# Layer 1's value projection in blocks between the index scores, and the search's tiles at other steps

**Profiler page.** How to read it: one execution, slowest core, us unless ns; L and a number is a source line. 1 busy time by engine, 2 the same in 40 slices (tenths; PEclk the granted TensorE clock), 3 DMA queues, 4 the chain that set the end, 5 groups by cost and what they waited for, 6 DMA issues and landing times. The chain is left out here.

```text
span 3091.1 us, 44961 instructions
## 1 busy us (share of the span) xinstructions
PE 2917.2 (94%) x17193; PEld 2577.6 (83%) x17193; DVE 1466.1 (47%) x2535; ACT 906.2 (29%) x1802; POOL 420.6 (14%) x682
## 2 busy tenths in 40 slices
PE   7999999989999999999989995997989999999996
PEld 3567567777999999999977795676979999999995
DVE  1023566534644353444464874753274535435354
ACT  1113343221420120212033774764052112012112
POOL 0000000000011111111000232661101111111110
PEclk8999889989999999999989997999999999999998
DMA  9440000011111111111020353102111111111111
GB/s 341 130 151 1 21 8 1 1 48 34 35 43 46 48 41 48 45 45 49 26 94 19 117 171 91 39 8 91 34 35 44 41 53 44 45 48 37 57 37 59
DMA packets 53374, 179.48 MB, mean 58 GB/s; under 512 B 7144, under 2 KB 15912, under 8 KB 48200
## 3 DMA queue, kind: packets, MB, share of 16 engines
q1 hardware_dynamic: 50880, 173.85, 17.2%
q10 hardware_dynamic: 2344, 3.61, 0.6%
HBM read 163.31 MB, written 13.51 MB: 57 GB/s over the span
## 5 line engine op out<-in xcount | busy, mean ns | idle before, releaser
L675 PE MATMUL ps<-t_hh,t_wh 128*128 128x352 f32 x2112 | 682.1, 323 | 3.5 <-DVE t_hl L450 3.5
L675 PE MATMUL ps<-t_hl,t_wh 128*128 128x352 f32 x2112 | 677.1, 321 | 0.0
L675 PE MATMUL ps<-t_hh,t_wlo 128*128 128x352 f32 x2112 | 676.7, 320 | 0.0
L787 DVE TENSOR_TENSOR t_wlo<-t_wraw,t_wh 128x1024 fp32r<-128x1024 f32 (+2 forms) x152 | 164.7, 1085 | 757.3 <-POOL t_wh L652 757.3
L675 PEld LDWEIGHTS ps<-t_hh,t_wh 128*128 128x128 f32 x2112 | 396.2, 188 | 4.8 <-DVE t_hl L450 4.6
L675 PEld LDWEIGHTS ps<-t_hl,t_wh 128*128 128x128 f32 x2112 | 396.8, 188 | 0.2
L675 PEld LDWEIGHTS ps<-t_hh,t_wlo 128*128 128x128 f32 x2112 | 396.0, 188 | 0.0
L761 ACT ACTIVATE t_u<-ps 128x320 f32<-128x320 f32 (+1 forms) x352 | 122.9, 389 | 910.1 <-PE ps L675 852.3
L675 PE MATMUL ps<-t_sh,t_wh 128*128 128x352 f32 x1056 | 341.4, 323 | 2.2 <-DVE t_xT L862 1.8
L675 PE MATMUL ps<-t_sh,t_wlo 128*128 128x352 f32 x1056 | 340.7, 323 | 0.0
L675 PE MATMUL ps<-t_sl,t_wh 128*128 128x352 f32 x1056 | 340.7, 323 | 0.0
(11 more groups left out here) (337 smaller groups left out, 4694.6 us busy)
## 6 DMA issues: line engine op xcount, KB each, us to landing
t_wraw<-in_wfi SPq DMA_DIRECT2D x88, 512.0 KB, 3.8
t_wada<-in_wada SPq DMA_DIRECT2D x32, 1024.0 KB, 6.4
t_bdsa<-in_wada SPq DMA_DIRECT2D x32, 512.0 KB, 6.3
t_wraw<-in_wfo SPq DMA_DIRECT2D x32, 384.0 KB, 3.2
t_wraw<-in_wfo SPq DMA_DIRECT2D x32, 320.0 KB, 2.9
t_bdsa<-in_wo SPq DMA_DIRECT2D x15, 512.0 KB, 8.3
t_xT<-in_xT SPq DMA_DIRECT2D x1, 4224.0 KB, 20.3
x_scratch<-t_xT SPq DMA_DIRECT2D x1, 4224.0 KB, 12.4
```

The costliest lines, as they stand in the source:

```text
L675: mm = nc.tensor.matmul(ps[:, bank, 0:NT], w[:, b, k], x[:, slots[k], cols], start=k == n == 0, stop=k == total - 1 and n == 2)
L787: nc.vector.tensor_tensor(wlo[:, b, 0:k], raw[:, b, 0:k], wh[:, b, 0:k].bitcast(F32), ALU.subtract) \
```

**Old kernel.**

| what | value |
|---|---|
| median of three runs | 3098.93 us |
| the profiled execution: time, span | 3092.91 us, 3091.1 us |
| TensorE (PE) busy | 2917.2 us, 94% of the span |
| VectorE, ScalarE, GpSimd busy | 1466.1, 906.2, 420.6 us |
| mean granted TensorE clock | 0.962 |
| index score matmuls (L2504) | 208 instructions, 1666.1 to 1731 us |
| value matmuls (L2480) | 216 instructions, 1871.3 to 1897 us |
| low half of a weight tile (L2630, VectorE) | 17, mean 1.225 us |
| output of a projection tile (L2571, ScalarE) | 24 to the queries, mean 0.442 us |

**Reference program.**

```python
def dsa_attend(q, qi, wi, k, v, ki, q_pos, k_pos, topk, rel_bias):
    dots = jnp.einsum('bqhd,bkd->bqhk', qi, ki, preferred_element_type=F32)
    score = jnp.einsum('bqhk,bqh->bqk', jax.nn.relu(dots), wi.astype(F32))
    adm = (k_pos[None, :] // CHUNK) <= (q_pos[:, None] // CHUNK)
    score = jnp.where(adm[None], score, NEG_INF)
    _, idx = lax.top_k(score, topk)
    ...
    vg = jax.vmap(lambda t, ii: t[ii])(v, idx)
    ...
def mix_odd(h, pos, past, j, W):
    z = h @ W['w_in_odd'][j]
    q, k, v, qi, ki, wi = split_cols(z, [DSA_HEADS * DSA_HD, DSA_KV_HEADS * DSA_HD, DSA_KV_HEADS * DSA_HD,
                                         IDX_HEADS * IDX_DIM, IDX_DIM, IDX_HEADS])
    ...
```

**Modification.** The two value weight tiles move up to places 5 and 6 of the order. The value pass is cut into its nine row blocks of 24 matmuls; one is issued after index score units 5, 16, 27, up to 93 of 104. VectorE makes the low halves of the two tiles that follow behind the sums of the index scores. The remaining ten tiles are given at steps 3, 6, 10, 13, 16, 20, 23, 26 and 30 of the search and one after its last step.

```diff
 VALUES = 15
-ODD_ORDER = (10, 11, 12, 13, 14, 8, 9, 0, 1, 2, 3, 4, 5, 6, 7, VALUES + 1, VALUES)
+ODD_ORDER = (10, 11, 12, 13, 14, VALUES + 1, VALUES, 8, 9, 0, 1, 2, 3, 4, 5, 6, 7)
 INDEX_TILES = 5
+SEARCH_TILES = INDEX_TILES + 2
 OWN_BANKS = 4
 
...
-TILE_AT = tuple(2 + i * 13 // 5 for i in range(12))
+TILE_AT = tuple((i + 1) * 10 // 3 for i in range(9))
...
+        def base(i):
+
+            return NTOK * i if i <= INDEX_TILES else NTOK * (i - 2) + len(VALUE_BLOCKS)
+
+
+        def between(g):
+
+            b, r = divmod(g, 11)
+            return b if r == 5 and b < 9 else None
...
                     if i == 2:
                         pool.wait_ge(S["ready"], len(ENTRY) - 1)
                     elif i > 2:
-                        pool.wait_ge(S["ready"], NTOK * (i - 1))
+                        pool.wait_ge(S["ready"], base(max(i - 1, SEARCH_TILES) if i >= SEARCH_TILES else i - 1))
...
-                for i in range(INDEX_TILES + 2):
+                for i in range(SEARCH_TILES + 2):
                     high(i)
-                late = INDEX_TILES + 2
+                late = SEARCH_TILES + 2
...
-                def values(i):
-
-
-
-                    pe.wait_ge(S["w_lo"], i + 2)
-                    for t, blocks in enumerate(VALUE_BLOCKS):
-                        n = NTOK * i + t
+                def value_block(b):
+
+                    (t, j), size = divmod(b, 2), P if b < 8 else TS
+                    n = base(INDEX_TILES) + t
+                    if j == 0:
+                        pe.wait_ge(S["w_lo"], SEARCH_TILES)
                         pe.wait_ge(S["moved"], n - OWN_BANKS + 1)
-                        for j, b in enumerate(blocks):
-                            size = P if b < 8 else TS
-                            to = ps[0:size, n % OWN_BANKS, 2 * P * j:2 * P * (j + 1)].rearrange("p (u m) -> p u m", u=2)
-                            for k in range(KT):
-                                for q, (x, w) in enumerate(((hh, wh), (hh, wlo), (hl, wh))):
-                                    mm = nc.tensor.matmul(to, x[:, k, b * P:b * P + size], w[:, :, k],
-                                                          start=k == q == 0, stop=k == KT - 1 and q == 2)
+                    to = ps[0:size, n % OWN_BANKS, 2 * P * j:2 * P * (j + 1)].rearrange("p (u m) -> p u m", u=2)
+                    for k in range(KT):
+                        for q, (x, w) in enumerate(((hh, wh), (hh, wlo), (hl, wh))):
+                            mm = nc.tensor.matmul(to, x[:, k, b * P:b * P + size], w[:, :, k],
+                                                  start=k == q == 0, stop=k == KT - 1 and q == 2)
+                    if b == VALUE_BLOCKS[t][-1]:
                         mm.then_inc(S["ready"], 1)
 
                 def tile(i):
                     pe.wait_ge(S["w_lo"], i + 1)
                     for t in range(NTOK):
-                        n = NTOK * i + t
+                        n = base(i) + t
                         if n >= OWN_BANKS:
                             pe.wait_ge(S["moved"], n - OWN_BANKS + 1)
...
+                        if between(g) is not None:
+                            value_block(between(g))
...
-                    elif i == ODD_TILES - 2:
-                        values(i)
-                    chunk = i - INDEX_TILES
+                    chunk = i - SEARCH_TILES
...
+                        done = between(g - 4)
+                        if done is not None and done in (b[-1] for b in VALUE_BLOCKS):
+                            values(done // 2)
...
-                late = INDEX_TILES
+                late = SEARCH_TILES
                 for step in range(STEPS):
                     sign(step // HALVES, step % HALVES)
                     if step in TILE_AT:
                         tile(late)
-                        if late - INDEX_TILES < len(late_chunks):
-                            late_rows(late - INDEX_TILES)
+                        if late - SEARCH_TILES < len(late_chunks):
+                            late_rows(late - SEARCH_TILES)
                         late += 1
+                for i in range(late, ODD_TILES):
+                    tile(i)
...
+                        if step == HALVES:
+                            rebase()
                         if step in TILE_AT and late < ODD_TILES:
                             low(late)
                             late += 1
-                        if step == HALVES:
-                            rebase()
...
-                for i in range(2, INDEX_TILES + 2):
+                for i in range(2, SEARCH_TILES):
                     low(i)
                 dve.wait_ge(S["wi_moved"], 2)
                 for u, s in enumerate(scored):
                     sums(s)
                     if u < len(find.signed):
                         key(u, s)
+                for i in range(SEARCH_TILES, SEARCH_TILES + 2):
+                    low(i)
```

More of the change, by code:

```diff
@@ L2368, in _ @@
                         sp.dma_start(m.xsave, m.xT[:]).then_inc(S["x_saved"], 16)
-                    if i == INDEX_TILES + 1:
+                    if i == SEARCH_TILES + 1:
                         sp.wait_ge(S["i_ready"], len(units))
-                    chunk = i - INDEX_TILES - 1
+                    chunk = i - SEARCH_TILES - 1
                     if not 0 <= chunk < len(late_chunks):
@@ L2540, in _, with values @@
                     act.dma_start(to, d["c_idx"]).then_inc(S["c_loaded"], 16)
[L2542 to L2547, removed]
+                def values(t):
+                    blocks = VALUE_BLOCKS[t]
+                    n, size = base(INDEX_TILES) + t, P if blocks[0] < 8 else TS
+                    act.wait_ge(S["ready"], n + 1)
+                    src = ps[0:size, n % OWN_BANKS, 0:2 * P * len(blocks)].rearrange("p (a m) -> p a m", a=len(blocks))
+                    nc.scalar.activation(v[0:size, blocks[0]:blocks[-1] + 1], src, ACT.Copy).then_inc(S["moved"], 1)
                 def index_weights():
@@ L2557, in tile @@
                     j = ODD_ORDER[i]
-                    if j >= VALUES:
-                        return values(i) if i == ODD_TILES - 2 else None
                     for t in range(NTOK) if part is None else (part,):
-                        n = NTOK * i + t if part is None else ENTRY.index((i, t))
+                        n = base(i) + t if part is None else ENTRY.index((i, t))
                         act.wait_ge(S["ready"], n + 1)
@@ L2724, in search @@
                 def search():
-                    late, last = INDEX_TILES + 2, [iter(()), iter(())]
+                    late, last = SEARCH_TILES + 2, [iter(()), iter(())]
                     for step in range(STEPS):
```

**After the run.** The edit hardly moved the run time (-0.3%).

The changed kernel takes 3088.23 us (median of seven runs, 3083.56 to 3095.95), the kernel before 3093.83 us in the same comparison (seven runs, 3090.08 to 3102.85). The ratio is 0.997, with a 95% interval of 0.9955 to 0.9984: the change gains 5 to 14 us. The profiled execution took 3085.18 us with a span of 3083.4 us, against 3092.91 and 3091.1 us.

A forecast was written before the change was run, and what follows sets the result against it. VectorE was taken to pace the index scores, then TensorE to be full up to the store; -26 + 4 + 6 + 3 = -13 us from 3098.9 us gave 3086 us, range 3077 to 3096.

The forecast's parts named there:

- What sets the end: Tail before attention: the first store leaves 0.5 us after TensorE's values end, attention starts 31.4 us later; both follow the last moved tile.
- The 26 us removed: TensorE's full stretch behind the index scores: moving the value matmuls out of it takes away 26 us.
- The stretch of the scores: Index scores (65 us) taking in 216 value matmuls: room 32 to 38 us, need 25.7 us, growth 4 us (2 to 9).
- The gap behind the scores: After the last score: the next tile's low half waits for the last sum, so TensorE stands about 6 us.
- The wait for banks in the search: Search steps 16 to 23: ScalarE may hold a tile's banks back, costing 3 us more.
- a near tie of ScalarE's work with TensorE's: In the search: ScalarE's signs, moves and waits take about 140 us or slightly more, against TensorE's 140 us.
- the first term: First number of the forecast sum: -26 us for the values taken from TensorE's full stretch.
- 2.1 us of the last: Last number of the forecast sum: +3 us for tile banks held back by ScalarE at search steps 16 to 23.

**Why the prediction held, and which term was mis-sized.**

The changed kernel took 0.3% less time (ratio 0.997, interval 0.9955 to 0.9984); forecast was a gain of 13 us, within 0.5%. The medians differ by 5.6 us, less than half of that. That the forecast time of 3086 us lies so near to the measured 3088.23 us is in part luck: the kernel before had a median of 3098.93 us in the three runs that the forecast started from and 3093.83 us in seven. The main cause of the small gain: 25.7 us of value matmuls left the stretch where TensorE was the limit, but the index scores, into which they went, grew by 12.3 us, from 64.9 to 77.2 us, because ScalarE had too few finished scores queued to work through a block of value matmuls and waited 26.8 us for TensorE (5.0 us before).

**What sets the end.** The prediction said that the store of the moved tiles, and attention behind it, follow TensorE's last matmul. They did: the store left 0.5 us behind the last tile and attention began 31.4 us later, before and after. With seven eighths of the value matmuls left out, the scores took 9.5 us less and the store came 7.5 us sooner after the first score.

**The 26 us removed.** They left as forecast: 25.7 us of value matmuls. A wait of 2.5 us that TensorE had ahead of them, for the value tiles' low half, went with them; the prediction had counted it as work of the tiles.

**The stretch of the scores, forecast at 4 us (2 to 9).** This is the step that failed. The prediction compared TensorE's idle weight loads (about 32 to 38 us) with the value matmuls (25.7 us) and took VectorE's four ReLU buffers for the store that rides out a block. It measured 12.3 us. The idle time was real, but it was not one hole: a score may start only when the ReLU of the score four places before it is done, so that TensorE can run only three scores ahead of ScalarE in its four PSUM banks. In the changed kernel's timeline of ScalarE a ReLU takes about 0.45 us, and behind seven of the nine blocks it stands still for 3.2 to 3.5 us:

```profile
1664.73 2.73 ACT L2589 ACTIVATE t_qd<-ps 128x448 f32<-128x448 f32 x6 [1.17 <-PE ps L2513]
1670.81 4.99 ACT L2589 ACTIVATE t_qd<-ps 128x448 f32<-128x448 f32 x11 [3.35 <-PE ps L2513]
1679.29 2.06 ACT L2589 ACTIVATE t_qd<-ps 128x512 f32<-128x512 f32 x4 [3.49 <-PE ps L2513]
...
1688.62 4.45 ACT L2589 ACTIVATE t_qd<-ps 128x512 f32<-128x512 f32 x11 [3.35 <-PE ps L2513]
```

A block of 24 matmuls lasts 2.9 us, yet ScalarE loses more: TensorE first stands about 0.6 us, and after the block a score needs 0.8 to 1.2 us to arrive (in the last row shown, issued at 1687.46, ReLU at 1688.62). Against these 4.5 us (2.9 + 0.6 + about 1) stand at most three queued scores of 0.45 us, so some 3.2 us are lost, as the rows show. ScalarE's own 45 us of work and its 32.2 us of waits make the 77.2 us. It lost the lead with which it would have kept VectorE fed, and VectorE waited 11.5 us for it. Three variants of the changed kernel, each with one thing changed and one trace, settle this. With the scores in six banks instead of four, the stretch fell to 70.3 us, and the time from the first score to the first store by 4.6 us. With eight ReLU buffers instead of four the stretch only fell to 75.4 us, and that time by 1.8 us. With the blocks cut in halves the stretch rose to 79.5 us, and that time by 2.7 us. So the lead between TensorE and ScalarE was short, not VectorE's buffers, and not TensorE's capacity. The whole times go the same way (3085.26, 3089.63 and 3089.86 us against 3095.69 us for the kernel before), but only the six banks and the halves differ there by more than the intervals of their ratios (0.9945 to 0.9974 and 0.9975 to 0.9995).

The row for TensorE misleads here: it shows 77.09 of 77.2 us busy, since the ends of matmuls are modelled and a score's time includes its way through the array. With six banks the same matmuls took 70.3 us.

The 0.6 us at the start of a block agrees with a rule of the Trainium skill, page "TensorEngine Tiling (Array Packing)", section "Tiling Modes", Key Properties: "Changing tiling mode (not just tile) drains the TensorE". The scores' weights are 64 rows deep and the values' 128, and the trace has 5.6 us of such time for nine block starts and 10.1 us for eighteen half blocks, one of which began with a wait of its own. No run here took the change of depth away alone.

**The gap behind the scores, forecast at 6 us.** It measured 5.4 us: the last sum ended at 1744.9, and one subtraction of 1.2 us later TensorE began at 1746.21. No run here gave the subtraction a place ahead of the last sums.

**The wait for banks in the search, forecast at 3 us for steps 16 to 23.** TensorE waited 2.1 us, once, for ScalarE to move a tile at step 16. The prediction had put such a wait down to a near tie of ScalarE's work with TensorE's. The rows show one long stand instead: at step 16, the first of the search's second half, ScalarE waits until VectorE has rescaled the scores, gives its three signs, and only then moves the tile:

```profile
PE ps L2501 <- ACT t_qd L2578: 2.1, 1, 2.1
```

```profile
1820.59 1.15 ACT L2615 ACTIVATE t_xT<-t_xT,t_sel_low 128x1024 bf16<-128x1024 f32 x1 [8.96 <-DVE t_xT L2702]
...
1823.92 1.12 ACT L2578 ACTIVATE t_qd<-ps 128x352 f32<-128x352 f32 x3
```

In the kernel before the stand was 7.3 us, the moves next to it came at steps 15 and 17, and TensorE did not wait. No run here moved the tile of step 16 to another step. The tiles took 5.1 us more in all, since TensorE's matmuls ran at half speed for a while after this wait and after the gap, which cost 2.7 us more (below).

**The sum.** Forecast -26 + 4 + 6 + 3 = -13 us; measured in the trace -28.2 (25.7 us of values and the 2.5 us wait ahead of them) + 12.3 + 5.4 + 5.1 = -5.4 us, and -5.6 us between the medians. The missed 2.2 us of the first term and 2.1 us of the last cancel; the stretch of the scores was three times its estimate and took more than half of the forecast gain. The range held because it allowed 10 us on that side.

**What to carry to other kernels.**

Idle time of an engine in a pipeline of three is not room for foreign work unless the next engine has enough queued to live through it: compare the length of the inserted block, plus the way back of the first result (here 2.9 + 0.6 + 1 us), with what is queued ahead of the next engine (here 3 scores of 0.45 us). If that falls short, add buffers at that joint first: two more banks took 6.9 us off the scores. Halving the pieces added 2.3 us, as half a block with its fixed cost (about 1.45 + 0.6 + 1 us) still exceeds what is queued; whether pieces small enough to fit would help, no run shows. Work moved out of the tail also needs its replacement's inputs ready: here TensorE stood 5.4 us because a low half was queued behind the very sums that the scores fed. And a tile that must be moved at the step where the moving engine stands longest (9.0 us at step 16) passes that stand on to TensorE.

**What the hardware showed that was not expected.**

After both new waits TensorE's matmuls ran at half speed for a while. The stretches of the changed kernel are: gap and first matmuls behind the scores, then the 2.1 us wait at step 16 of the search and the matmuls behind it.

```profile
1741.00:1746.20 5.20, 0.00 (x0) 0.00 (x0) 4.82 (x7) 4.04 (x8) 2.02 (x2) 0.63 0.77 251
1746.20:1749.20 3.00, 2.99 (x10) 2.99 (x11) 3.00 (x9) 1.55 (x3) 2.17 (x8) 0.50 1.00 366
1749.20:1755.00 5.80, 5.80 (x39) 5.80 (x37) 5.69 (x21) 5.44 (x11) 2.62 (x14) 1.00 0.11 42
1822.30:1824.40 2.10, 0.04 (x1) 0.00 (x0) 0.00 (x0) 2.10 (x6) 0.94 (x6) 0.98 0.86 248
1824.40:1829.00 4.60, 4.59 (x19) 4.59 (x20) 2.56 (x7) 4.48 (x10) 2.63 (x10) 0.64 0.51 205
```

From 1746.2 to 1749.2 the granted clock is 0.50, and a matmul of 352 columns starts every 0.29 us instead of 0.16: ten of them cost 1.3 us more. After the wait of only 2.08 us at 1822.3 the clock averages 0.64 over 4.6 us, and eleven matmuls start at the slow rate: 1.4 us more. Each of the two waits thus cost more than its length. It was the same in the traces of all four variants: a wait of 2.05 or 2.06 us at step 16, and behind it stretches with a granted clock of 0.50 to 0.57. But it does not follow from the length of a wait alone. In the kernel before, TensorE waited 2.52 us ahead of the values, and the clock stayed at 1.00:

```profile
1868.80:1871.30 2.50, 0.04 (x1) 0.04 (x1) 2.48 (x5) 2.50 (x4) 1.04 (x1) 1.00 0.01 3
1871.30:1874.30 3.00, 3.00 (x25) 3.00 (x26) 2.96 (x10) 2.89 (x7) 1.72 (x9) 1.00 0.00 0
```

What made the difference stays open. The Trainium skill, page "TensorE: Matmul & The Clock Gate", section "What's actually happening", names two levels, 1.2 GHz after idling and 2.4 GHz when busy; 0.50 and 1.00 here agree with them.
